# Strassen weight sums by accumulating DMAs, and a new order of VectorE's work

## What was changed

VectorE no longer forms the four sums. GpSimd issues four DMAs of 1 MB for each chunk that add into a slot: three from another slot in SBUF, and one (t3) from `w2` in HBM. They run one after the other. VectorE's work in each unit is written out in a new order: the additions and reductions that empty accumulator banks stand behind the first low parts of the unit, and `evict` and the low parts of Strassen halves take other places.

```diff
+S_SUM = {"p5": "t1", "p6": "t2", "p4": "t4", "p7": "t3"}
+T_DONE = {"t1": 16, "t2": 32, "t4": 48, "t3": 64}
...
 # SyncE, before the reload of sraw[3]
-                                sp.wait_ge(t_sum, p.at("s", 1) * 8)
+                                sp.wait_ge(t_sum, p.at("s", 1) * 64)
...
 # ScalarE, s_split
-                elif name == "p6":
-                    act.wait_ge(t_sum, p.at("s") * 8 + 4 + 2 * j)
-                elif name == "p4":
-                    act.wait_ge(t_sum, p.at("s") * 8 + 7 + j)
+                elif j == 0:
+                    act.wait_ge(t_sum, p.at("s") * 64 + T_DONE[S_SUM[name]])
...
 # VectorE: raw_sum, own_slots and blend go; one written-out order for each of the three units comes
-            def raw_sum(o, a, j, landed=None, after=None, split=None):
...
+            def plain_lo(u, i):
                 kind = "pair" if u == 2 else "heads"
+                dve.wait_ge(hi_ready, p.at("half", 1))
+                n = p.n["half"]
+                dve.tensor_tensor(split_weights(wlo, kind, n), half_weights(raw, kind, i),
+                                  split_weights(whi, kind, n).bitcast(F32), ALU.subtract).then_inc(lo_ready, 1)
+                p.bump("half")
+                used[u, i] = p.n["half"]
+
+            def up_first():
+                plain_lo(0, 0)
+                add_block(0, 2, used[2, 5] - p.n["half"], 14)
+                marked(formed["s2"])
+                dve.scalar_tensor_tensor(out=a12, in0=a12, scalar=-1.0, in1=a11, op0=ALU.mult,
+                                         op1=ALU.subtract).then_inc(form_sum, 1)
+                plain_lo(0, 1)
+                add_block(1, 1, used[2, 7] - p.n["half"], 14)
+                plain_lo(0, 2)
+                plain_lo(0, 3)
+                form_lo(0)
+                plain_lo(0, 4)
+                plain_lo(0, 5)
+                s_lo("p6", 0)
+                evict(1, "p2", tp[:, 0, :], ((0, 2),))
+                plain_lo(0, 6)
+                plain_lo(0, 7)
+                s_lo("p6", 1)
...
+            def up_second():
+                plain_lo(1, 0)
+                dve.wait_ge(form_ready, p.at("s") * 2 + 1)
+                head_sum(1, 0)
+                head_sum(1, 1)
+                plain_lo(1, 1)
+                head_sum(1, 2)
+                head_sum(1, 3)
+                form_lo(1)
+                s_lo("p5", 0)
+                s_lo("p5", 1)
+                plain_lo(1, 2)
+                evict(2, "p6", at[:, 0, :], ((0, 3),))
+                plain_lo(1, 3)
+                head_lo(1, 0)
+                s_lo("p4", 0)
+                s_lo("p4", 1)
...
+            def down(first=False, final=False):
+                plain_lo(2, 0)
+                if not first:
+                    dve.wait_ge(form_ready, p.at("s") * 2)
+                head_sum(2, 0)
+                head_sum(2, 1)
+                plain_lo(2, 1)
+                head_sum(2, 2)
+                head_sum(2, 3)
+                if not final:
+                    s_lo("p1", 0)
+                if not first:
+                    evict(-2, "p7", at[:, 0, :], ((1, 2), (1, 3)))
+                plain_lo(2, 2)
+                plain_lo(2, 3)
+                head_lo(2, 0)
...
 # GpSimd
+            def add_into(o, a):
+                pool.dma_start(sraw[o], a, accum_op=ALU.add).then_inc(t_sum, 16)
+
+            for g in range(CHUNKS - 1):
+                at_ = BLEND_AT + 2 * HALVES - PLACE_OF[2, 0] + g * CHUNK_HALVES
+                pool.wait_ge(lo_ready, at_ + PLACE_OF["p1", 1] + 1)
+                pool.wait_ge(s_in[1], 16 * (g + 1))
+                if g:
+                    pool.wait_ge(t_sum, 64 * g)
+                add_into(0, sraw[1])
+                pool.wait_ge(t_sum, 64 * g + T_DONE["t1"])
+                pool.wait_ge(s_in[3], 32 * g + 16)
+                add_into(3, sraw[0])
+                pool.wait_ge(t_sum, 64 * g + T_DONE["t2"])
+                pool.wait_ge(lo_ready, at_ + PLACE_OF["p2", 1] + 1)
+                add_into(2, sraw[3])
+                pool.wait_ge(t_sum, 64 * g + T_DONE["t4"])
+                pool.wait_ge(lo_ready, at_ + CHUNK_HALVES + PLACE_OF["p6", 1] + 1)
+                add_into(1, mlp_w2[1][g * CHUNK + NB:g * CHUNK + 2 * NB, 3 * NB:4 * NB]
+                         .rearrange("(k p) n -> p k n", p=P))
```

More of the change, by code:

```diff
@@ L2891, in marked @@
                 dve.wait_ge(dve_step, p.at("step", v - p.n["step"]))
[L2893 to L2955, removed]
@@ L2957, in blend @@
-            def blend(u, first=False, final=False):
-                kind = "pair" if u == 2 else "heads"
[L2959 to L2969, removed]
+            def plain_lo(u, i):
+                kind = "pair" if u == 2 else "heads"
+                dve.wait_ge(hi_ready, p.at("half", 1))
[4 more added lines that the diff above has]
+                used[u, i] = p.n["half"]
@@ new lines, in up_first @@
+            def up_first():
[16 more added lines that the diff above has]
+                s_lo("p6", 1)
+                p.bump("unit")
+                p.bump("block", 2)
@@ new lines, in up_second @@
+            def up_second():
[15 more added lines that the diff above has]
+                s_lo("p4", 1)
+                plain_lo(1, 4)
+                plain_lo(1, 5)
+                head_lo(1, 1)
+                evict(3, "p5", at[:, 1, :], ((1, 3),))
+                s_lo("p7", 0)
+                s_lo("p7", 1)
+                plain_lo(1, 6)
+                evict(4, "p4", tp[:, 1, :], ((1, 2),))
+                plain_lo(1, 7)
+                s_lo("p3", 0)
+                s_lo("p3", 1)
+                p.bump("unit")
+                p.bump("block", 2)
@@ new lines, in down @@
+            def down(first=False, final=False):
[14 more added lines that the diff above has]
+                head_lo(2, 0)
+                if not final:
+                    s_lo("p1", 1)
+                if not first:
+                    evict(-1, "p3", at[:, 1, :], ((0, 3),))
+                plain_lo(2, 4)
+                plain_lo(2, 5)
+                head_lo(2, 1)
+                if not final:
+                    s_lo("p2", 0)
+                plain_lo(2, 6)
+                if not final:
+                    dve.wait_ge(hid_ready, p.at("hid"))
+                    formed["s1"] = mark(dve.tensor_tensor(a22, a22, a21, ALU.subtract))
+                    marked(formed["s1"])
+                    formed["s3"] = mark(dve.tensor_tensor(a21, a11, a21, ALU.subtract))
+                plain_lo(2, 7)
+                if not final:
+                    evict(None if first else 0, "p1", at[:, 0, :], ((0, 2),))
+                    marked(formed["s3"])
+                    formed["s2"] = mark(dve.scalar_tensor_tensor(out=a11, in0=a11, scalar=-1.0, in1=a22,
+                                                                 op0=ALU.mult, op1=ALU.subtract))
+                    s_lo("p2", 1)
@@ L3000, in _ @@
             p.n["s"], p.n["step"] = 0, steps[0]
-            blend(2, True)
+            down(first=True)
             with dve.Fori(0, BLEND_TRIPS) as r:
@@ L3004, in _ @@
                 for _ in range(2):
-                    blend(0)
-                    blend(1)
+                    up_first()
+                    up_second()
                     p.bump("s")
-                    blend(2)
+                    down()
                 p.leave(BLEND_TRIPS)
@@ L3011, in _ @@
             steps[0] = formed["s2"] = p.n["step"]
-            blend(0)
-            blend(1)
-            blend(2, final=True)
+            up_first()
+            up_second()
+            down(final=True)
             unit("pair", last_pair)
```

## The computation

```python
D_MODEL, SEQ, D_FF = 2048, 256, 4 * 2048
def sq_relu_mlp(xn, w1, w2):
    return jnp.square(jax.nn.relu(xn @ w1)) @ w2
...
    ff = sq_relu_mlp(rmsnorm(h, norm_mlp[layer]), mlp_w1[layer], mlp_w2[layer])
    h = h + ff.astype(h.dtype)
```

## The kernel as it stood

| | before |
|---|---|
| median of 3 runs | 2482.68 us |
| lowest and highest | 2480.83, 2484.99 us |
| profiled execution's own time | 2485.26 us |
| its span | 2483.2 us |
| TensorE matmul busy | 2398.7 us, 97% |
| VectorE busy | 1642.1 us, 66% |
| ScalarE busy | 1236.0 us, 50% |
| GpSimd busy | 345.3 us, 14% |
| granted TensorE clock, mean | 0.985 |
| HBM traffic over the span | 202 GB/s |

### One profiled run, no edit

The page is one execution under the profiler, slowest core; times in us unless marked ns, Lnnn a source line. Parts: engine busy times, 40 slices in busy tenths (PEclk is TensorE's granted clock), DMA queues, the critical chain, the costliest instruction groups (busy, mean ns, idle before and its releaser), DMA issues.

```text
span 2483.2 us, 32175 instructions
## 1 busy us (share of the span) xinstructions
PE 2398.7 (97%) x12350; PEld 2016.2 (81%) x12350; DVE 1642.1 (66%) x2041; ACT 1236.0 (50%) x1629; POOL 345.3 (14%) x469
## 2 busy tenths in 40 slices
PE   9999999999999999999999999999889898898988
PEld 7888888888888888788888888898778777777776
DVE  5446554556665568888666476666777767777676
ACT  7545454556444444344454455566454454454544
POOL 0033210004280014555201000000000000000001
PEclk9999999999999999999999999999999899999999
DMA  9755565555666667878867688647466464564643
GB/s 358 249 176 187 174 211 175 177 170 169 190 193 193 188 207 240 244 242 261 262 199 215 231 245 270 203 153 237 136 198 209 128 204 141 194 206 145 204 136 136
DMA packets 345093, 500.02 MB, mean 201 GB/s; under 512 B 18904, under 2 KB 184640, under 8 KB 344688
## 3 DMA queue, kind: packets, MB, share of 16 engines
q1 hardware_dynamic: 319792, 471.37, 59.3%
q0 software_dynamic: 3888, 14.02, 1.9%
q10 hardware_dynamic: 21264, 12.59, 1.7%
HBM read 483.06 MB, written 19.08 MB: 202 GB/s over the span
## 4 chain that ended last, share of the span: by engine, by line
PE 89%; DVE 5%; issue 3%; ACT 2%; DMA 0%; DVEq 0%; SPq 0%; ACTq 0%
PE acc L747 14%; PE acc L749 14%; PE acc L748 14%; PE acc L1184 10%; PE acc L1393 9%; PE acc L1192 5%; PE acc L1402 4%; PE acc L1431 2%; PE acc L1432 2%; PE acc L1433 2%; PE at L834 2%; PE tp L810 1%; PE at L1373 1%; PE at L1375 1%; PE at L1376 1%
## 5 line engine op out<-in xcount | busy, mean ns | idle before, releaser
L2141 DVE TENSOR_TENSOR wlo<-raw,whi 128x1024 fp32r<-128x1024 f32 x592 | 761.7, 1293 | 541.4 <-ACT whi L1494 538.3
L1494 ACT ACTIVATE whi<-raw 128x1024 fp32r<-128x1024 f32 x600 | 630.7, 1059 | 663.0 <-PE acc L749 402.4
L747 PE MATMUL acc<-whi,yt_hi 128*128 128x512 f32 x960 | 378.4, 394 | 3.3 <-DVE h L2189 1.8
L749 PE MATMUL acc<-whi,yt_lo 128*128 128x512 f32 x960 | 374.1, 390 | 0.0
L748 PE MATMUL acc<-wlo,yt_hi 128*128 128x512 f32 x960 | 373.8, 389 | 0.0
L2051 ACT ACTIVATE whi<-raw 128x1024 fp32r<-128x1024 f32 x168 | 176.4, 1058 | 282.1 <-PE acc L1402 173.2
L2962 DVE TENSOR_TENSOR wlo<-raw,whi 128x1024 fp32r<-128x1024 f32 x176 | 214.8, 1220 | 145.4 <-ACT whi L2051 136.7
L1393 PE MATMUL acc<-x,whi 128*128 128x512 f32 x896 | 233.9, 417 | 51.1 <-DVE h L2189 29.6
L747 PE MATMUL acc<-whi,x 128*128 128x512 f32 x672 | 265.9, 396 | 0.0
L1184 PE MATMUL acc<-x,whi 128*128 128x512 f32 x1088 | 262.5, 391 | 0.0
L749 PE MATMUL acc<-whi,x 128*128 128x512 f32 x672 | 262.0, 390 | 0.0
(11 more groups left out here) (274 smaller groups left out, 3193.5 us busy)
## 6 DMA issues: line engine op xcount, KB each, us to landing
raw<-in_mlp_w SPq DMA_DIRECT2D x228, 1024.0 KB, 5.7
raw<-in_ab_w_in SPq DMA_DIRECT2D x56, 1024.0 KB, 5.1
arena<-in_mlp_w SPq DMA_DIRECT2D x35, 1024.0 KB, 7.4
raw<-in_cd_w_in SPq DMA_DIRECT2D x32, 1024.0 KB, 5.8
raw<-in_ab_w_out SPq DMA_DIRECT2D x16, 1024.0 KB, 5.1
raw<-in_cd_w_out SPq DMA_DIRECT2D x16, 1024.0 KB, 6.7
raw<-in_xa_wkv SPq DMA_DIRECT2D x14, 1024.0 KB, 11.8
raw<-in_xa_wq SPq DMA_DIRECT2D x16, 512.0 KB, 4.6
```

The source lines that it names most:

```text
L747: pe.matmul(a, xh, whi[:, w, kk], start=opens and kk == 0, stop=False)
L749: last = pe.matmul(a, xl, whi[:, w, kk], start=False, stop=closes and kk == 1)
L1494: act.activation(split_weights(whi, kind, p.n["half"] + i), half_weights(raw, kind, i), ACT.Copy)\
L2141: dve.tensor_tensor(split_weights(wlo, kind, n), half_weights(raw, kind, i), split_weights(whi, kind, n).bitcast(F32), ALU.subtract).then_ ...
```

## Timing with the edit

The edit saved 3.9% of the run time.

The changed kernel took 2385.16 us (median of 4 runs, 2381.64 to 2388.06) beside 2481.76 us for the kernel before: a ratio of 0.9611, 95% interval 0.9591 to 0.963, or 96.6 us less. The forecast was 2438 us.

What follows compares the result with a forecast made beforehand. In the Strassen chunks TensorE does the work, held up by VectorE's order. 2482.7 us, less 51 us of waits, plus 7 us for DMA, gave 2438 us, range 2410 to 2495 us.

Steps and rivals of the forecast that it cites:

- TensorE waits at three gates, 68 us in all, and emptying the banks first opens them: Strassen chunks: TensorE idles 68.2 us where matmuls open accumulators VectorE must empty; emptying after each unit's first low part shortens waits.
- Three quarters of the waits are won, -51 us: At the three accumulator openings in the Strassen chunks: three quarters of the 68 us of TensorE waiting disappears, -51 us.
- The sum priced the waits alone: Whole kernel: 2482.7 us before, less 51 us of TensorE waiting, plus 7 us for DMA, gives 2438 us.
- Taking 9.7 us of weight sums a chunk off VectorE helps, and one of them stands between or before the reductions at a head-sum gate: VectorE in each Strassen chunk: eight weight sums of 1.215 us leave; one runs between or before reductions emptying head-sum accumulators.
- The DMA engines pay, +7 us: DMA engines in each Strassen chunk: four accumulating 1 MB transfers at 6.2 us each, later load landings, charged +7 us.
- The way to a slower kernel, four times a load's price: DMA engines: accumulating transfers at four times a load's price need 105 us a chunk, ending near 2515 us; slower: 0.20.

## Looking back

### Why the prediction was wrong

The main cause of the 96.6 us is the place of the work that empties accumulator banks in VectorE's order, and it pays twice. TensorE waited 68.2 us for VectorE, in 20 waits at the three points of a chunk where a matmul opens a bank (the gates), and behind most of these waits its matmuls ran at a lower clock. With VectorE's order changed alone, and all weight sums left on it, the kernel took 2379.9 us against 2482.3 before; the kernel with both parts of the change took 2385.2 us.

- *TensorE waits at three gates, 68 us in all, and emptying the banks first opens them.* Right. In the changed kernel no wait for VectorE is left, and 6.4 us of others; with the order alone 3.1 us.
- *Three quarters of the waits are won, -51 us.* Too small. TensorE's idle time in the stage fell by 64.9 us.
- *The sum priced the waits alone.* This is the step that failed: it had no term for the matmuls behind a wait. 16 of them took 6.50 us right behind a wait of 3.79 us, and 3.82 us later on. TensorE's clock has two levels, 1.2 and 2.4 GHz; the granted clock, a mean of the two, was 0.77 of full over the 15 us around that wait and 0.95 over the stage, and 0.99 in the changed kernel. The matmuls' busy time fell by 33.7 us, a third of the gain. That it is the clock and the idle time ahead of it was shown apart: with the waits filled by matmuls that nothing uses, and the gates no earlier, the kernel before became 25.2 us faster, and its own matmuls were busy for 31.8 us less. The Trainium skill, "TensorE: Matmul & The Clock Gate", section "HAM oscillation — how this bites in real kernels", describes a kernel in which a wait for DMA in each turn of the loop brings the clock back to half rate. By that, this case's traces agree for 15 of the 20 waits, which are for VectorE; behind the other five the clock stayed at 1.00. The sign stood in the rows of the kernel before: a clock of 0.95 in the Strassen stage, in a kernel that has 1.00 up to 1720 us.
- *Taking 9.7 us of weight sums a chunk off VectorE helps, and one of them stands between or before the reductions at a head-sum gate.* The first holds only where sums stood ahead of a gate, and the second was misread: in the timeline from which it was taken the sum starts at 2094.86 us, behind the second reduction (2094.26 us), and low parts stood between the two. With the DMAs alone and the old order, the gate behind the addition to h, which had weight sums ahead of it, fell from 29.6 to 1.8 us, the two others kept 38.5 us, and the kernel took 2455.6 us. On top of the new order the DMAs bring nothing: 2387.3 us with them and 2381.6 us without, side by side, with intervals that overlap.
- *The DMA engines pay, +7 us.* About right, as far as the runs tell. An accumulating transfer took 5.4 us of 16 engines per MB, against 6.2 estimated and 3.0 for a load. With the transfers cut to 8 of 2048 elements the kernel took 2376.7 us, 8.5 us under the changed one. The changed one stood 5.7 us above the order alone, which is not clear of the intervals. The way to a slower kernel, four times a load's price, was not met: the factor is 1.8.

From the forecast of -44 us to the 98.6 us between the two profiled spans, the slower matmuls make 33.7 us, for which the sum had nothing. The other 20.9 us are idle time, of which the sum counted 51 less 7 us and the traces show 64.9.

### What to carry to other kernels

Before moving work off an engine because it is busy, look at what stands in its queue ahead of the instruction that the critical engine waits for. Here an exchange of order gave all of the gain, although VectorE was then busy for 84 of 100 us instead of 72. Price a repeated wait of TensorE as the wait and the slower matmuls behind it: here 34 us on top of 65 us, which the stage's granted clock (0.95 against 1.00 elsewhere) had announced. A change of two parts wants each part run alone: here one of them was worth nothing beside the other.

### What the runs showed of the hardware

- Behind each of the six waits of 2.83 to 2.86 us at the opening of the unit that multiplies with `w2`, and behind each of the seven of 3.7 to 5.5 us at the opening of the first unit, the next 10 us had a granted clock of 0.69 to 0.85. Behind the seven waits of 3.0 to 3.1 us at the third gate it was 0.83 twice and 1.00 five times. So the length of a wait alone did not say whether it cost clock. At the lower level the 512-column matmuls started 0.43 us apart (at 2032 us), at the higher 0.23 us (at 2059 us). With fills that left at most 1.6 us of any wait idle, the stage was granted 1.00.
- An accumulating DMA of 1 MB from SBUF to SBUF landed in 9.6 us and one from HBM in 11.4 us (medians of a window of 100 us that also carried 22.7 MB of loads); a load landed in 7.8 us beside them and in 5.7 us in the kernel with the order alone. GpSimd spent 0.86 us on the issue of the first kind and 1.30 us on that of the second.
- The runs of the changed kernel are spread more widely than those of the order alone (2381.4 to 2388.3 us against 2381.2 to 2382.8 us on one chip). The one at 2381.4 us was granted 0.999 over the whole program, the three above 2387 us 0.996 and 0.997.
- In each of the three profiled executions with full transfers TensorE waited twice at openings of the first unit, in the third and fifth chunk: 3.8 and 2.6 us in the changed kernel, 2.4 and 2.3 us in its fastest run, 2.9 and 2.9 us with the DMAs alone. The order alone had 1.4 and 1.7 us at these places, the kernel with the cut transfers none, and the kernel before 5.2 and 5.5 us there against 3.7 to 3.8 us in the other five chunks. What came on top there is not shown: with full transfers, the addition and the high part that open the gate had ended before TensorE went on.
